# A decoder trunk's layer norm on column strips, transposes by transfer, and a new placing of the arena

### Which function is being tuned?

```python
for l in range(DEPTH):                      # DEPTH = 2, x (8, 2048, 1024)
    h = rmsnorm(x, norm_mix_pre[l])
    proj = h @ w_in[l]
    (q, k, v, g_ret, sc_b, sc_c, sc_x, cf_a, cf_b, gate_logits) = jnp.split(proj, split_idx, axis=-1)
    # retention branch: rotary, chunkwise retention, per-head norm
    y_ret = (jax.nn.silu(g_ret) * o) @ w_ret_out[l]
    u = causal_dwconv(sc_c * sc_x, sc_conv_w[l])            # 3 taps
    y_sc = (sc_b * u) @ w_sc_out[l]
    glu = cf_a * jax.nn.sigmoid(cf_b)
    c = causal_dwconv(glu, cf_conv_w[l], cf_conv_b[l])      # 31 taps, 512 channels
    c = jax.nn.silu(layernorm(c, cf_ln_g[l], cf_ln_b[l]))   # over the 512 channels
    y_cf = c @ w_cf_out[l]
    gates = jax.nn.sigmoid(gate_logits).reshape(B, S, N_BRANCH, D)
    merged = gates[:, :, 0] * y_ret + gates[:, :, 1] * y_sc + gates[:, :, 2] * y_cf
    x = x + rmsnorm(merged @ w_o[l], norm_mix_post[l])
    h = rmsnorm(x, norm_ffn_pre[l])
    up = causal_dwconv(h @ w_up[l], ffn_conv_w[l])          # 3 taps, 2 x 2816 channels
    gate, val = jnp.split(up, 2, axis=-1)
    x = x + rmsnorm((jax.nn.silu(gate) * val) @ w_down[l], norm_ffn_post[l])
```

### What was edited?

- The mean and mean square of the layer norm, for both halves of the 1024 tokens, go to four strips of 32 partitions of one bank, by 16 matmuls with 32 weight columns. ScalarE and VectorE take the square, variance and root on 64 partitions at once, and the sync queue spreads mean and root over the 128 partitions with 16 transfers.
- The layer norm's 8 output pieces are laid one by one between the steps of the short convolution, instead of in pairs.
- In the second norm of each pass, tiles 0 to 5 are turned by transposing transfers; tiles 6 and 7 stay on TensorE. The opening of the up projection runs four half blocks first, then the rest in parts of 256, 128 and 128 columns.
- `WD` and `ACTT` swap places in the arena, other tiles move with them, and the loads of the down weights are issued from the end of the layer norm through the first five blocks of the merge, instead of in the norm and the first blocks of `up`.
- The bank order of the projections is turned, as the bank count is no longer set to 0 ahead of `down`.

```diff
-LAG = 3
...
-TURNS = (2, 3, 4, 5, 0, 1, 2, 3, 0, 1, 4, 5,
-         2, 3, 4, 5, 2, 3, 4, 5, 2, 3, 4, 5, 3, 2, 4, 5, 3, 4, 5, 2, 3, 4,
-         5, 2, 3, 4, 5, 2, 3, 4, 5, 2, 3, 4, 5, 2, 3, 4, 5, 2, 3, 4, 5, 2)
+TURNS = (4, 5, 2, 3, 0, 1, 4, 5, 0, 1, 2, 3,
+         4, 5, 2, 3, 4, 5, 2, 3, 4, 5, 2, 3, 5, 4, 2, 3, 5, 2, 3, 4, 5, 2,
+         3, 4, 5, 2, 3, 4, 5, 2, 3, 4, 5, 2, 3, 4, 5, 2, 3, 4, 5, 2, 3, 4)
...
-    YC = [place(92 + 4 * i, [1024], F32) for i in range(2)]
+    YC = [place(52 + 4 * i, [1024], F32) for i in range(2)]
+    MU1, RN1 = place(32, [512], F32), place(34, [512], F32)
     MU, RN = [place(76 + 2 * i, [512], F32) for i in range(2)], [place(80 + 2 * i, [512], F32) for i in range(2)]
     LNT, LNT2 = [place(84 + 2 * i, [512], F32) for i in range(2)], [place(88 + 2 * i, [512], F32) for i in range(2)]
     MT = place(24, [8, 1024], BF16)
-    SGM = [place(40 + 2 * i, [512], F32) for i in range(3)]
-    MM_, TM = [place(46 + 2 * i, [512], F32) for i in range(2)], [place(50 + 2 * i, [512], F32) for i in range(2)]
-
-    WD, ACTT = place(0, [NFF, 1024], BF16), place(44, [NFF, 1024], BF16)
+    SGM = [place(88 + 2 * i, [512], F32) for i in range(3)]
+    MM_, TM = [place(94 + 2 * i, [512], F32) for i in range(2)], [place(98 + 2 * i, [512], F32) for i in range(2)]
+
+    ACTT, WD = place(0, [NFF, 1024], BF16), place(44, [NFF, 1024], BF16)
     ACC = [[place(88 + 8 * i + 4 * gv, [1024], F32) for gv in range(2)] for i in range(2)]
 
-    PN = {"f": [place(76 + 4 * i, [1024], F32) for i in range(2)], "m": [place(88 + 4 * i, [1024], F32) for i in range(2)]}
-    HN = {"f": [place(84 + 2 * i, [1024], BF16) for i in range(2)], "m": [place(96 + 2 * i, [1024], BF16) for i in range(2)]}
+    PN = {"f": [place(4 * i, [1024], F32) for i in range(2)], "m": [place(88 + 4 * i, [1024], F32) for i in range(2)]}
+    HN = {"f": [place(8 + 2 * i, [1024], BF16) for i in range(2)], "m": [place(96 + 2 * i, [1024], BF16) for i in range(2)]}
 
     JUNK_Y, JUNK_X = 0, 1
-    SQ = {"f": [place(72 + 2 * i, [1024], BF16) for i in range(2)], "m": [place(100 + 2 * i, [1024], BF16) for i in range(2)]}
+    SQ = {"f": [place(12 + 2 * i, [1024], BF16) for i in range(2)], "m": [place(100 + 2 * i, [1024], BF16) for i in range(2)]}
...
-            return sub == "m" and s > 0
+            return sub == "m" and s > 0 or sub == "f" and t < 6
...
             def ln(s):
-                for pt in range(2):
-                    k = (s, pt)
-                    for what, src in (("m", CB), ("e2", CSQ)):
-                        if what == "m":
-                            b, free = banks.take(("ln", what) + k, ln_act, k + ("msq",))
-                        else:
-                            b, free = banks.take(("ln", what) + k, ln_dve, k + ("var0",))
-                        freed(free)
-                        pe.wait_ge(cf_act, (s, 3, pt, "csq"))
-                        for j in range(4):
-                            t = pe.e.matmul(PS[:, b, :], lhsT=ONEC[:], rhs=src[:, j, pt * 512:(pt + 1) * 512], start=j == 0, stop=j == 3)
-                        t.then_inc(ln_mm.h, ln_mm.inc(k + (what,)))
+                b, free = banks.take(("ln", s), ln_dve, (s, "var0"))
+                freed(free)
+                pe.wait_ge(cf_act, (s, 3, 1, "csq"))
+                for j in range(4):
+                    for g, (src, pt) in enumerate(((CB, 0), (CB, 1), (CSQ, 0), (CSQ, 1))):
+                        t = pe.e.matmul(PS[g * 32:(g + 1) * 32, b, :], lhsT=ONEC[:, 0:32], rhs=src[:, j, pt * 512:(pt + 1) * 512],
+                                        start=j == 0, stop=j == 3)
+                t.then_inc(ln_mm.h, ln_mm.inc(s))
             def sc(s):
                 sc_front(s, 0)
@@ -691,8 +688,6 @@
                             y = pe.e.matmul(PS[:, b + h, :], lhsT=MT[:, kc, t * 128:(t + 1) * 128], rhs=Wo[:, kc, :],
                                             start=kc == 0, stop=kc == 7)
                     y.then_inc(y_mm.h, y_mm.inc(k))
-                    if t >= LAG:
-                        transposes(s, "f", t - LAG)
...
                 block_ready(s, "up0")
                 b00, b01 = take(0, 0), take(0, 1)
                 part(b00, 0, 0, 0, 512)
+                part(b01, 0, 1, 0, 512)
+                block_ready(s, "up1")
                 b10 = take(1, 0)
-                transposes(s, "f", 5, b10 + 1)
-                part(b01, 0, 1, 0, 512)
+                part(b10, 1, 0, 0, 512)
                 b11 = take(1, 1)
-                block_ready(s, "up1")
-                part(b10, 1, 0, 0, 512)
+                part(b11, 1, 1, 0, 512)
                 transposes(s, "f", 6, b11 + 1)
-                part(b11, 1, 1, 0, 512)
+                ht_ready(s, "f", 4)
                 ht_ready(s, "f", 5)
+                part(b00, 0, 0, 512, 768)
+                part(b01, 0, 1, 512, 768)
                 transposes(s, "f", 7, b10 + 1)
                 ht_ready(s, "f", 6)
-                part(b00, 0, 0, 512, 896)
-                part(b01, 0, 1, 512, 896)
+                part(b00, 0, 0, 768, 896)
+                part(b01, 0, 1, 768, 896)
                 ht_ready(s, "f", 7)
                 part(b00, 0, 0, 896, 1024)
                 part(b01, 0, 1, 896, 1024)
@@ -743,7 +740,6 @@
                         part(b, j, gv, 512, 1024)
 
             def down(s):
-                banks.g = 0
...
+                act.wait_ge(glu_out, (s, 3))
                 act.e.activation(out=YC[j % 2][:, pt * 512:(pt + 1) * 512], in_=PJ[j % 2][:, 2 + pt * 512:2 + (pt + 1) * 512],
                                  func=AF.Copy, scale=PV[:, l, c:c + 1]).then_inc(sc_act.h, sc_act.inc((s, j, pt, "y")))
 
             def ln_means(s):
-                for pt in range(2):
-                    k = (s, pt)
-                    act.wait_ge(ln_mm, k + ("m",))
-                    act.e.activation(out=MU[pt], in_=bank(("ln", "m") + k), func=AF.Copy).then_inc(ln_act.h, ln_act.inc(k + ("mu",)))
-                    act.e.activation(out=RN[pt], in_=bank(("ln", "m") + k), func=AF.Square).then_inc(ln_act.h, ln_act.inc(k + ("msq",)))
+                act.wait_ge(ln_mm, s)
+                act.e.activation(out=RN1[0:64], in_=bank(("ln", s))[0:64], func=AF.Square).then_inc(ln_act.h, ln_act.inc((s, "msq")))
+                act.e.activation(out=MU1[0:64], in_=bank(("ln", s))[0:64], func=AF.Copy).then_inc(ln_act.h, ln_act.inc((s, "mu")))
 
             def ln_roots(s):
                 act.e.preload_act_table_set("natural_log_exp_and_others")
-                for pt in range(2):
-                    k = (s, pt)
-                    act.wait_ge(ln_dve, k + ("var",))
-                    act.e.activation(out=RN[pt], in_=RN[pt], func=AF.Ln).then_inc(ln_act.h, ln_act.inc(k + ("ln",)))
-                    act.wait_ge(ln_act, k + ("ln",))
-                    act.e.activation(out=RN[pt], in_=RN[pt], func=AF.Exp, scale=-0.5).then_inc(ln_act.h, ln_act.inc(k + ("r",)))
+                act.wait_ge(ln_dve, (s, "var"))
+                act.e.activation(out=RN1[0:64], in_=RN1[0:64], func=AF.Ln).then_inc(ln_act.h, ln_act.inc((s, "ln")))
+                act.wait_ge(ln_act, (s, "ln"))
+                act.e.activation(out=RN1[0:64], in_=RN1[0:64], func=AF.Exp, scale=-0.5).then_inc(ln_act.h, ln_act.inc((s, "r")))
                 act.e.preload_act_table_set("silu_and_others")
 
-            def ln_out(s, pt, js):
+            def ln_out(s, pt, j):
                 l = s % 2
                 act.wait_ge(art_in[0], (s, 6))
                 act.wait_ge(art_in[1], (s, 7))
-                for j in js:
-                    act.wait_ge(ln_dve, (s, pt, "n", j))
-                    act.e.activation(out=ACFT[:, j, pt * 512:(pt + 1) * 512], in_=LNT2[j % 2], func=AF.Silu,
-                                     scale=PV[:, l, PV_LNG + j:PV_LNG + j + 1], bias=PV[:, l, PV_LNB + j:PV_LNB + j + 1]
-                                     ).then_inc(ln_act.h, ln_act.inc((s, pt, "c", j)))
+                act.wait_ge(ln_dve, (s, pt, "n", j))
+                act.e.activation(out=ACFT[:, j, pt * 512:(pt + 1) * 512], in_=LNT2[j % 2], func=AF.Silu,
+                                 scale=PV[:, l, PV_LNG + j:PV_LNG + j + 1], bias=PV[:, l, PV_LNB + j:PV_LNB + j + 1]
+                                 ).then_inc(ln_act.h, ln_act.inc((s, pt, "c", j)))
 
             def sc(s):
                 sc_front(s, 0, 0)
@@ -921,29 +913,34 @@
                 last_tap(s, 0, 0)
                 ln_means(s)
                 last_tap(s, 0, 1)
+                ln_roots(s)
                 sc_front(s, 1, 0)
-                ln_roots(s)
+                last_tap(s, 1, 0)
                 sc_front(s, 1, 1)
-                last_tap(s, 1, 0)
-                ln_out(s, 0, (0, 1))
+                last_tap(s, 1, 1)
                 sc_front(s, 2, 0)
-                last_tap(s, 1, 1)
-                ln_out(s, 0, (2, 3))
+                ln_out(s, 0, 0)
+                ln_out(s, 0, 1)
+                last_tap(s, 2, 0)
+                ln_out(s, 0, 2)
```

(107 more changed lines are left out.)

### What does the profiler show before the change?

One profiled execution on the slowest core, in us unless ns is written; L12 is line 12 of the kernel. 1 busy time (PEld: TensorE's weight loads), 2 busy tenths in 40 slices (PEclk: granted clock), 3 DMA queues, 4 the chain that ended last, 5 costly groups with the idle time before them and its releaser, 6 DMA issues.

```text
span 2142.5 us, 31938 instructions; the slowest of 8 cores (2139.5 to 2142.5 us)
## 1 busy us (share of the span) xinstructions
PE 2097.1 (98%) x11060; PEld 969.3 (45%) x11060; DVE 1300.0 (61%) x1877; ACT 828.1 (39%) x1297; POOL 527.6 (25%) x661
## 2 busy tenths in 40 slices
PE   5999999999999999999999999999999999999997
PEld 2444444444444444444444444444444444444443
DVE  4666457774476446776456644687637564488742
ACT  3263235442236225544224522554322552264421
POOL 1121025432112104443211200444311120054320
PEclk9999999999999999999999999999999999999999
DMA  9763358732275345963556534694315743388201
GB/s 188 157 113 73 68 97 144 124 69 50 67 141 97 74 80 99 168 108 64 150 135 119 106 67 84 108 168 79 74 27 116 135 81 72 73 135 149 40 30 50
DMA packets 96093, 212.95 MB, mean 99 GB/s; under 512 B 49472, under 2 KB 49600, under 8 KB 89280
## 3 DMA queue, kind: packets, MB, share of 16 engines
q0 software_dynamic: 31104, 148.91, 39.9%
q1 hardware_dynamic: 47424, 57.80, 11.0%
q10 hardware_dynamic: 17408, 4.20, 1.4%
HBM read 336.64 MB, written 12.65 MB: 163 GB/s over the span
## 4 chain that ended last, share of the span: by engine, by line
PE 93%; DMA 2%; DVE 2%; SPq 1%; issue 1%; ACT 0%; POOL 0%; DVEq 0%; ACTq 0%; POOLq 0%
PE PS L708 27%; PE PS L663 15%; PE PS L759 14%; PE PS L624 8%; PE PS L676 8%; PE PS L513 5%; PE PS L475 5%; PE PS L691 4%; PE PS L490 3%; PE PS L456 2%; DMA PVt<-pv 1%; PE PS L640 1%; DVE arena L1035 1%; SPq L1612 1%; PE PS L441 1%
## 5 line engine op out<-in xcount | busy, mean ns | idle before, releaser
L708 PE MATMUL PS<-HT,RING 128*128 128x512 bf16 (+2 forms) x2880 | 611.2, 374 | 1.6 <-DVE arena L1394 1.0
L708 PEld LDWEIGHTS PS<-HT,RING 128*128 128x128 bf16 x2880 | 278.1, 98 | 327.6 <-issue 3.4
L663 PE MATMUL PS<-HT,RING 128*128 128x512 bf16 x1536 | 362.8, 379 | 0.0
L759 PE MATMUL PS<-arena 128*128 128x512 bf16 x1400 | 303.5, 379 | 0.0
L972 ACT ACTIVATE arena<-PS,PVt 128x1024 f32<-128x1024 f32 x176 | 195.0, 1113 | 269.7 <-PE PS L708 269.7
L1555 POOL TENSOR_TENSOR arena<-arena 128x1024 bf16<-128x1024 f32 x88 | 207.1, 2353 | 352.9 <-DVE arena L1389 175.1
L1386 DVE SCALAR_TENSOR_TENSOR arena<-PS,PVt,arena 128x1023 f32<-128x1023 f32 x176 | 225.6, 1282 | 111.8 <-ACT FH L974 68.0
L1350 DVE SCALAR_TENSOR_TENSOR arena<-arena,PS 128x512 f32<-128x512 f32 x192 | 132.0, 687 | 251.7 <-PE PS L676 249.3
L949 ACT ACTIVATE arena<-PS 128x512 f32<-128x512 f32 x192 | 114.6, 597 | 376.2 <-PE PS L663 375.7
L1444 POOL DMA_DIRECT2D RING<-wst x172 | 98.4, 575 | 588.4 <-PE PS L676 460.8
L1389 DVE SCALAR_TENSOR_TENSOR arena<-PS,PVt,arena 128x1022 f32<-128x1022 f32 x176 | 225.5, 1281 | 18.7 <-DVE arena L1386 0.5
(11 more groups left out here) (98 smaller groups left out, 1951.8 us busy)
## 6 DMA issues: line engine op xcount, KB each, us to landing
RING<-wst POOLq DMA_DIRECT2D x104, 512.0 KB, 7.4
RING<-wst POOLq DMA_DIRECT2D x32, 1152.0 KB, 9.7
arena<-wst POOLq DMA_DIRECT2D x44, 512.0 KB, 7.2
RING<-wst POOLq DMA_DIRECT2D x20, 1024.0 KB, 8.8
arena<-glu SPq DMA_DIRECT2D x64, 263.0 KB, 5.3
RING<-wst POOLq DMA_DIRECT2D x16, 768.0 KB, 12.9
X<-x SPq DMA_DIRECT2D x16, 512.0 KB, 6.8
out<-arena SPq DMA_DIRECT2D x16, 512.0 KB, 2.8
```

What stands on the lines that cost most here:

```text
L663: t = pe.e.matmul(PS[:, b, :], lhsT=Wg[:, kc, br * 128:(br + 1) * 128], rhs=HT[:, kc, sl], start=kc == 0, stop=kc == 7)
L708: u = pe.e.matmul(PS[:, b + lo // 512, lo % 512:lo % 512 + hi - lo], lhsT=W[:, kc, gv * 128:(gv + 1) * 128], rhs=HT[:, kc, lo:hi], start=k ...
L759: y = pe.e.matmul(PS[:, b + h, :], lhsT=ACTT[:, kc, t * 128:(t + 1) * 128], rhs=WD[:, kc, h * 512:(h + 1) * 512], start=kc == 0, stop=kc = ...
```

### How fast was the old version?

| | us |
|---|---|
| median of 3 runs | 2143.04 (2142.85 to 2143.25) |
| the profiled execution | 2144.04 |
| its span, slowest core | 2142.5 (all cores 2139.5 to 2142.5) |
| TensorE busy | 2097.1 (98%) |
| VectorE busy | 1300.0 (61%) |
| ScalarE busy | 828.1 (39%) |
| GpSimd busy | 527.6 (25%) |
| chain that ended last, TensorE | 93% |
| TensorE idle before transposes (L441), waiting for VectorE's post-norm gain (L1035) | 5.3 in all, 4 times |
| transposing transfers into `HT`, median from issue to landing | 2.8 |
| transposing transfers of the retention output, median | 5.7 (11.3 for the two that fell in 128 to 350 us) |
| DMA share from 298.4 to 328.2 us (`wo` of pass 0) | 0.85 |

### What did the forecast say?

The prediction took TensorE, busy for 98% of the span, to bound the kernel. It summed 10.4 (layer norm) + 10.8 (transposes) + 1.3 (gaps) = 22.5 us, to 2120.5 us; predicted 2121 us, range 2117 to 2130 us.

### Faster or slower?

Run time stayed within half a per cent, down by 0.43%.

The kernel with the change takes 2133.39 us (median of 5 runs, 2131.49 to 2137.22) against 2143.16 us; ratio 0.9957, 95% interval 0.9941 to 0.9973. That is faster by 9 to 10 us, where 22 us were forecast and 2130 us was the end of the range. Measured again in a later series it took 2132.70 us, ratio 0.9943 (0.9914 to 0.9973). In some executions, of the kernel before too, the cores of one half of the chip were granted a lower clock and took longer; the comparisons leave these out.

The account below looks back on a forecast made before the run.

Parts of the forecast that it names:

- The layer norm's matmuls: Layer norm means and squares: 16 strip matmuls take about 0.9 us instead of 3.45; 2.6 us saved a pass, 10.4 over four.
- The transposes: Second norm: six of eight transpose sets leave TensorE, 0.44 us each; 2.7 us a pass, 10.8 us in all.
- The gaps around them: Second norm: old gaps of 5.3 us in all go, new ones of about 1 us a pass come; net gain 1.3 us.
- said to fit behind its tile: Second norm: transposing transfers into HT land in 2.8 us in the median elsewhere, which fits behind each tile.
- the spread was called safe: Layer norm: mean and root are spread by 16 small transfers, but VectorE takes them up some 8 us later.
- The strongest way to the other side: Late spread and transposing transfers make TensorE wait 6+ us a pass at merge and opening: about 2146 us; slower 0.03.

### Why the prediction missed

**The layer norm's matmuls: right.** It was forecast that four strips cost what one full matmul costs, 2.6 us less a pass. The 16 strip matmuls hold TensorE for 0.98 us instead of 3.45 us; from them to the merge a pass takes 32.07 us instead of 34.53 us, so 2.46 us a pass and 9.8 us in all. The Trainium skill, "TensorE: Matmul & The Clock Gate", section "Why this matters for your kernels", says that matmuls of few weight columns run side by side in the array when each puts its output on its own 32 partitions; the trace agrees, with 16 starts in 0.98 us where 16 full matmuls need 3.45 us.

**The transposes: right. The gaps around them: wrong.** Leaving TensorE, 24 sets of transposes were to give 10.8 us (24 times 0.44 us is 10.6), and smaller gaps 1.3 us, 12.1 us in all. From the start of the output projection to the start of the down projection the four passes together became 8.2 us shorter (741.2 to 733.0 us). The sets did leave, 0.446 us each, 10.7 us. Cutting the opening of the up projection into smaller pieces took 16 more matmuls a pass and 0.15 us in all. The rest is waiting: what the queue stood still in this stretch, beyond what its matmuls hold, rose from 8.3 to 10.6 us. In the first pass the gaps fell only from 2.15 us (1.86 and 0.29) to 1.62 us (0.70, 0.26, 0.37 and 0.29), and each gap costs 0.16 us more than its listed length, so four are dearer than two. In the last two passes a new wait came in front of the up projection, for a transposing transfer into `HT` that was said to fit behind its tile:

```profile
1357.84 7.07 PE L703 MATMUL PS<-HT,RING 128*128 128x512 bf16 x32 [0.69 <-DMA HT<-arena]
1876.37 7.33 PE L703 MATMUL PS<-HT,RING 128*128 128x512 bf16 x32 [0.63 <-DMA HT<-arena]
```

**Not in the sum: the end of the kernel.** Before, all queues waited 5.0 us at the closing barrier for TensorE's queue, after the last output had landed. In the change this wait is 0.2 us. From the last matmul to the end of the span it is 12.8 us before and 7.9 us after, 4.8 us of gain that nobody had counted. With the layer norm part left as before the wait is 0.2 us too, so it is not that part that removed it; why TensorE's queue came late there is not shown. The line of the sync queue's waits, before and then in core 1 of the change:

```profile
SPq L1664 <- PEq L1664: 5.0, 1, 5.0
```

```profile
SPq L1664 <- PEq L1664: 0.2, 1, 0.2
```

The merge itself, 124.3 us in each pass after against 124.4 to 124.7 us before, gives another 0.8 us. Together these make 9.8 + 8.2 + 4.8 + 0.8 = 23.6 us, and the cores without a standstill do end some 24 us earlier. That most cores meet the forecast of 22.5 us is luck: 3.9 us too much for the opening and 0.6 us for the layer norm are made up for by 5.6 us that were not in the sum.

**The step that failed: the spread was called safe.** The prediction put the spread of mean and root by 16 small transfers at nothing, as "VectorE takes them up some 8 us later". Core 1 of the change, the root on ScalarE, the 16 transfers on the sync queue and VectorE's first use:

```profile
141.55 0.63 ACT L897 ACTIVATE arena<-arena 64x512 f32<-64x512 f32 x1
138.68 12.67 SPq L1622 DMA_DIRECT2D arena<-arena  x16
151.69 0.69 DVE L1293 TENSOR_TENSOR arena<-arena 128x512 f32<-128x512 bf16 x1
```

From the root at 142.2 us to VectorE's use at 151.7 us there are 9.5 us, so the 8 us were there. But the transfers need nearly all of it: the four with the first half's root are issued one after another until 144.1 us, and the last of them lands at 150.3 us, 8.1 us after the root. What is left is 1.4 us, and 0.3 to 3.6 us over all passes of the change without a standstill. The Trainium skill, "DMA: Bandwidth & Descriptors", section "Rules for kernel authors", says that for transfers under 64 KB one pays mostly overhead and should join many small ones to a large one. These have 64 KB each, just at that limit, and the trace points the same way: the 16 take 12.0 us from the first issue to the last, with 1.1 us among it in which the queue waited for the root.

**What used up the slack, and the main cause of the missing 10 us.** In some passes the DMA of a core comes nearly to rest, for 5 to 8 us (19 instead of 244 GB/s), just before the spread has to land. VectorE then waits 10.9 to 12.0 us for it, TensorE in the merge 5.3 us, the granted clock falls to its lower level (1.2 GHz, 0.50) behind the gaps, and the core ends about 13 us late. This hit 12 of 40 cores, but at least one in every execution, and the slowest core counts. That the wait is the way is shown: with the transfers left out the kernel took 2119.96 us, and with the transfers made but VectorE not waiting for them 2119.93 to 2121.39 us, while the standstills went on (5 and 3 in 32 passes).

**What makes the standstill.** Not the spread: it shows without it, and with the spread delayed until the transposes had landed 8 of 24 timed cores still ended late. It sets in when a weight load with rows of 9,216 bytes begins while transposing transfers of the retention output move. With that load held until the two last transposes had landed, 64 profiled passes showed no standstill, against 15 in 192 without, and the time fell from 2132.70 to 2125.91 us on the same chip, the ranges lying apart. Some 6 us over the 2119.96 us of the kernel without the spread stayed: the held load goes out beside the spread, and VectorE still waited up to 4.7 us at a time. So that moment of the load is shown to be needed for the standstill here. Whether it is the transposes that matter or the end of the load before, which the held load no longer follows at once, is not separated; how the DMA engines come to wait for one another is inferred from the packets' lengths. The kernel before has the same meeting and showed no standstill in 32 passes, where 2 or 3 would be expected at the others' rate: whether it has them too is open, and nothing there would wait for them.

**The strongest way to the other side was closer than its chance says.** It had the late spread in all passes and all cores, at 2146 us, and gave it 3 in 100. What happened is the same wait in 1 pass of 13; with 32 passes in each execution and a metric that takes the slowest core, a rare stop costs nearly as much as one in the same pass of every core, and the range had no room for it. With the norm part left as before, the kernel took 2129.9 to 2133.2 us: as it stands, the layer norm's part of the change, worth 10 us on a quiet core, added nothing that could be measured.

### What carries over to other kernels?

Look at all cores' spans before the slowest one's profile: a few cores set apart in another place each time mean a rare event, and on a metric of the slowest core its chance is to be multiplied by the number of cores and passes. A new wait for a transfer is priced from the moment its data are ready, through the issue of all its pieces, to the landing, and against the time at which the reader arrives; here 1.4 us of slack did not do, as VectorE waited up to 12.0 us in a standstill. Moving work from a broadcast on TensorE to one by DMA swaps a sure 2.5 us for that risk.

### What did the runs show of the hardware?

- A core's DMA can nearly stop, for 5.0 to 8.4 us in 15 cases, when a weight load of 9,216-byte rows sets in while transposing transfers are in flight: in one of them 15 packets of 9,216 bytes took 6.8 to 6.9 us instead of 0.7 us. The Trainium skill, "DMA: Bandwidth & Descriptors", section "Rules for kernel authors", says that a transpose next to ordinary transfers needs nothing, which there is a matter of right results; in time, transposing transfers and such a load going out together were not always free here.
- Transfers of 64 KB from one queue were issued at 0.64 us distance in the median (core 1): 16 of them took 12.0 us from the first to the last, with a wait of 1.1 us for the root between. From issue to landing one took 7.6 us in the median.
- A gap of 5.3 us in TensorE's work was followed by a stretch at the lower clock: the windows show 0.50 granted from 185 to 190 us, and eight matmuls took 3.62 us instead of 1.89 us.
- Matmuls with 32 weight columns on four strips of 32 partitions hold the queue a quarter as long: 16 of them 0.98 us, 16 full ones 3.45 us.
